# First past values loaded into the buffer of the turned states, the sample rows' root moved among the key copies, the second row tile loaded and turned within the first query products

### Which function is being tuned?

```python
h = rmsnorm(x, norm_mix)
q, k, v, z, dt_raw, xbc = split(h @ w_in)
q, k = partial_rope(rmsnorm(q)), partial_rope(rmsnorm(k))
att = dilated_attention_prompt(q, k, v)                          # prompt rows
att = dilated_attention_sample(q, k, v, win_k_past, win_v_past)  # sample rows: past keys and values
y_ssm, conv_state, ssm_state = ssm_branch(xbc, dt_raw, z, ...)   # ends in rmsnorm(y * silu(z), out_gain)
x = x + concat(att, y_ssm) @ w_out
x = x + memory_attend(rmsnorm(x), mem_k, mem_v, w_q, q_gain, w_o)
x = x + moe_ffn(rmsnorm(x), ...)                                 # 32 experts, 4 for each row
```

### What was edited?

Four edits. In the list of loads, `V0` takes buffer 4 (after the turned states) and `K3` buffer 2 (after `K0`); `Vold` comes ahead of `K3`, and the buffers of `wout0` and `wout1`, `mem0` and `mem1` are exchanged to match. The square and the root of the sample rows come after key copy 20 in place of 12, followed by an Exp of one column into a free place. The loads of the second and third row tiles and of the convolution state are issued behind the query weights. The second tile is turned after six of the eight products of the first query tile, and VectorE keeps the first tile's columns ahead of norming the second.

```diff
--- before.py
+++ after.py
@@ -53,11 +53,11 @@
          ("z", 3, 1, "proj_ready", 9), ("xbc0", 4, 1, "xbc_ready", 4), ("xbc1", 5, 1, "xbc_ready", 8),
          ("h0", 0, 1, "states_stored", 32), ("Kold", 1, NB, "scores_s_ready", 2), ("K0", 2, 1, "scores_s_ready", 1),
          ("K1", 3, 1, "scores_s_ready", 1), ("scratch", 4, 0, "y_carried_ready", 2), ("K2", 5, 1, "scores_s_ready", 2),
-         ("K3", 4, 1, "scores_s_ready", 2), ("V0", 2, 1, "att_rows_ready", 1), ("V1", 3, 1, "att_rows_ready", 1),
-         ("Vold", 0, NB, "att_rows_ready", 2), ("V2", 1, 1, "att_rows_ready", 2), ("V3", 5, 1, "att_rows_ready", 2),
-         ("wout0", 4, 1, "mixed_ready", 5), ("wout1", 2, 1, "mixed_ready", 5), ("wmk", 3, 1, "mkv_ready", 2),
+         ("V0", 4, 1, "att_rows_ready", 1), ("Vold", 0, NB, "att_rows_ready", 2), ("K3", 2, 1, "scores_s_ready", 2),
+         ("V1", 3, 1, "att_rows_ready", 1), ("V2", 1, 1, "att_rows_ready", 2), ("V3", 5, 1, "att_rows_ready", 2),
+         ("wout0", 2, 1, "mixed_ready", 5), ("wout1", 4, 1, "mixed_ready", 5), ("wmk", 3, 1, "mkv_ready", 2),
          ("wmv", 0, 1, "mkv_ready", 4), ("wmq", 1, 1, "mq_ready", 3), ("wmo", 5, 1, "mixed_ready", 10),
-         ("mem0", 4, 2, "att_rows_ready", 3), ("mem1", 2, 2, "att_rows_ready", 3),
+         ("mem0", 2, 2, "att_rows_ready", 3), ("mem1", 4, 2, "att_rows_ready", 3),
          ("mem2", 3, 2, "att_rows_ready", 4), ("mem3", 1, 2, "att_rows_ready", 4)]
 U = {unit[0]: i for i, unit in enumerate(UNITS)}
 
@@ -407,7 +407,7 @@
 
 
             pe.wait_ge(sem("consts_loaded"), 32)
-            transpose_rows(XN, (0, 1), 0)
+            transpose_rows(XN, (0,), 0)
 
             def turn_sample_rows():
 
@@ -429,6 +429,8 @@
                     if 2 * g + t == 5:
                         pe.wait_ge(sem("conv_state_kept"), 1)
                     for k in range(KT):
+                        if g == 0 and t == 0 and k == 6:
+                            transpose_rows(XN, (1,), 0)
                         last = mm(PS[:, 2 * g + t, :], hT[:, k, t * P:(t + 1) * P], w[:, k, :],
                                   start=k == 0, stop=k == KT - 1)
                     last.then_inc(sem("proj_ready"), 1)
@@ -1292,8 +1294,8 @@
             v.memset(small[:, 8:512], 0.0).then_inc(sem("small_cleared"), 1)
             dve.wait_ge(sem("consts_loaded"), 32)
             norm_rows(X, 0)
+            keep_columns(0, "norm_mix", (0,))
             norm_rows(X, 1)
-            keep_columns(0, "norm_mix", (0,))
             norm_rows(X, 2)
             keep_columns(0, "norm_mix", (1, 2))
             dve.wait_ge(sem("params_loaded"), 32)
@@ -2070,12 +2072,13 @@
             s.copy(HOUT, PS[:, 0, :].rearrange("p (c n) -> p c n", c=4)).then_inc(sem("state_rows_kept"), 1)
             keep_keys(4, 10)
 
-            keep_keys(10, 12)
+            keep_keys(10, 20)
             act.wait_ge(sem("y_gated"), 3)
             square_y(2)
             act.wait_ge(sem("y_squared"), 3)
             root(RS, SSQ, 512)
-            keep_keys(12, 22)
+            s.activation(sm(6, 1), cst("eps"), ACT.Exp)
+            keep_keys(20, 22)
 
             for g in range(2):
                 act.wait_ge(sem("max_ready"), 3 + g)
@@ -2353,9 +2356,6 @@
             sp.dma_start(X[:, 0, :], a["x_prompt"][0, 0:P]).then_inc(sem("x_first_loaded"), 16)
             sp.dma_start(CN[:, 0:P + 1], a["consts"][:, 0:P + 1]).then_inc(sem("consts_loaded"), 16)
             sp.dma_start(CP[:, :], a["col_params"]).then_inc(sem("consts_loaded"), 16)
-            sp.dma_start(X[:, 1, :], a["x_prompt"][0, P:SEQ]).then_inc(sem("x_loaded"), 16)
-            sp.dma_start(X[0:NTS, 2, :], a["x_sample"].rearrange("b t d -> (b t) d")).then_inc(sem("x_loaded"), 16)
-            sp.dma_start(SC[0:24], a["state_conv"].rearrange("l b i c -> (l b i) c")).then_inc(sem("state_conv_loaded"), 16)
             w_in = a["w_in"][0].rearrange("(k p) n -> p k n", p=P)
             in_col = dict(q=0, k=512, v=1024, z=1536, xbc0=2056, xbc1=2568)
 
@@ -2405,6 +2405,10 @@
                     continue
                 load(name)
                 if u == 0:
+                    sp.dma_start(X[:, 1, :], a["x_prompt"][0, P:SEQ]).then_inc(sem("x_loaded"), 16)
+                    sp.dma_start(X[0:NTS, 2, :], a["x_sample"].rearrange("b t d -> (b t) d")).then_inc(sem("x_loaded"), 16)
+                    sp.dma_start(SC[0:24], a["state_conv"].rearrange("l b i c -> (l b i) c")
+                                 ).then_inc(sem("state_conv_loaded"), 16)
                     sp.dma_start(CN[:, P + 1:NC], a["consts"][:, P + 1:]).then_inc(sem("params_loaded"), 16)
                     sp.dma_start(RP[:, :], a["row_params"].to_broadcast([P, NR])).then_inc(sem("params_loaded"), 16)
                 if u == 3:
```

### What did one profiled run look like?

The page is one execution under the profiler, slowest core; times in us unless marked ns, Lnnn a source line. Parts: engine busy times, 40 slices in busy tenths (PEclk is TensorE's granted clock), DMA queues, the critical chain, the costliest instruction groups (busy, mean ns, idle before and its releaser), DMA issues.

```text
span 1311.2 us, 16129 instructions
## 1 busy us (share of the span) xinstructions
PE 1256.5 (96%) x6658; PEld 532.0 (41%) x6658; DVE 409.3 (31%) x661; ACT 220.4 (17%) x464; POOL 26.5 (2%) x45
## 2 busy tenths in 40 slices
PE   6998988999999999999999999999999999999997
PEld 3467753455553333333333333333333333333332
DVE  1237951343442332222322222332222222222223
ACT  2116562224220110001110000110000011100000
POOL 0002310000000000000000000000000000000000
PEclk9989998999889999999999999999999999999999
DMA  9354069653969999999999999999999999999994
GB/s 346 133 181 180 2 234 395 257 200 101 405 234 395 429 427 427 427 427 427 429 427 427 428 428 427 428 427 427 428 427 426 430 427 427 428 427 426 429 427 181
DMA packets 54562, 470.78 MB, mean 359 GB/s; under 512 B 6321, under 2 KB 6577, under 8 KB 27876
## 3 DMA queue, kind: packets, MB, share of 16 engines
q1 hardware_dynamic: 52724, 463.69, 85.5%
q0 software_dynamic: 1776, 6.14, 1.4%
HBM read 463.94 MB, written 5.88 MB: 358 GB/s over the span
## 4 chain that ended last, share of the span: by engine, by line
PE 68%; DMA 19%; DVE 8%; ACT 2%; SPq 1%; issue 1%; DVEq 0%; ACTq 0%
PE PS L1121 25%; PE PS L1192 14%; DMA params<-in_w_gate_up 6%; PE PS L1100 6%; DMA arena<-in_w_gate_up 6%; DMA ring<-in_w_gate_up 6%; PE PS L432 4%; PE PS L461 3%; DVE arena L1853 2%; PE PS L816 2%; PE PS L777 2%; DVE arena L1851 1%; DVE arena L1848 1%; PE PS L1180 1%; ACT arena L2236 1%; PE PS L738 1%
## 5 line engine op out<-in xcount | busy, mean ns | idle before, releaser
L1121 PE MATMUL PS<-ring,arena 128*64 128x512 f32 x1376 | 312.2, 596 | 4.7 <-DMA ring<-in_w_gate_up 4.5
L1833 DVE TENSOR_TENSOR X<-X,PS 128x1024 f32<-128x1024 f32 (+1 forms) x99 | 120.3, 1217 | 538.9 <-PE PS L1100 538.9
L1121 PEld LDWEIGHTS PS<-ring,arena 128*64 128x64 f32 x1376 | 93.6, 136 | 212.6 <-issue 186.3
L1192 PE MATMUL PS<-ring,params 128*64 128x512 f32 x688 | 154.7, 597 | 0.0
L1121 PE MATMUL PS<-arena 128*64 128x512 f32 x496 | 113.3, 596 | 3.3 <-DMA arena<-in_w_gate_up 3.2
L1100 PE MATMUL PS<-arena 64*128 64x512 f32 x396 | 111.2, 640 | 0.9 <-ACT arena L2246 0.9
L2236 ACT ACTIVATE arena<-arena 128x512 f32<-128x512 f32 x32 | 20.1, 629 | 533.6 <-DVE arena L1848 533.6
L1192 PEld LDWEIGHTS PS<-ring,params 128*64 128x64 f32 x688 | 46.5, 137 | 104.3 <-issue 104.3
L1121 PEld LDWEIGHTS PS<-arena 128*64 128x64 f32 x496 | 34.0, 137 | 78.5 <-issue 68.1
L1848 DVE TENSOR_SCALAR arena<-PS 128x512 f32<-128x512 f32 x32 | 22.1, 692 | 134.3 <-PE PS L1121 134.3
L1145 PE MATMUL PS<-arena 128*128 128x256 f32 x256 | 63.8, 392 | 0.0
(11 more groups left out here) (342 smaller groups left out, 1107.7 us busy)
## 6 DMA issues: line engine op xcount, KB each, us to landing
ring<-in_w_gate_up SPq DMA_DIRECT2D x86, 2048.0 KB, 30.5
ring<-in_w_down SPq DMA_DIRECT2D x43, 2048.0 KB, 32.9
arena<-in_w_gate_up SPq DMA_DIRECT2D x31, 2048.0 KB, 32.4
arena<-in_w_down SPq DMA_DIRECT2D x11, 2048.0 KB, 31.2
params<-in_w_gate_up SPq DMA_DIRECT2D x11, 2048.0 KB, 31.3
params<-in_w_down SPq DMA_DIRECT2D x10, 2048.0 KB, 32.6
ring<-in_w_in SPq DMA_DIRECT2D x6, 2048.0 KB, 17.5
ring<-in_cache_win_k SPq DMA_DIRECT2D x4, 2048.0 KB, 8.8
```

What stands on the lines that cost most here:

```text
L1121: last = mm(PS[64 * half:64 * half + 64, GU_BANKS[nb], :], XT[i // GROUP][:, k, i % GROUP, :], w[:, k % 2, c:c + 512], start=False, stop=k ...
L1192: last = mm(PS[64 * half:64 * half + 64, DOWN, :], AT[:, k % 4, 64 * (k // 4):64 * (k // 4) + 64], w[:, k % 4, half * 512:(half + 1) * 512 ...
L1833: v.tensor_tensor(x, x, PS[0:n, b:b + 2, :], ALU.add).then_inc(sem("scatter_added"), 1)
```

### What were the times without the change?

| | |
|---|---|
| measured, median of 3 (lowest to highest) | 1313.47 us (1312.77 to 1316.18) |
| the profiled execution: its time, its span | 1313.37 us, 1311.2 us |
| PE, DVE, ACT busy | 96%, 31%, 17% |
| 0 to 15 us: PE busy, DMA | 4.84 us, 295 GB/s |
| 150 to 170 us: PE busy, DMA | 18.00 us, 112 GB/s |
| 170 to 190 us: PE busy, DMA | 16.33 us, 137 GB/s |
| 190 to 210 us: PE busy, DMA | 13.91 us, 395 GB/s |
| 210 to 230 us: PE busy, DMA | 19.88 us, 401 GB/s |
| 330 to 1280 us: PE busy, DMA | 930.82 us, 419 GB/s, DMA share 0.99 |

### Faster or slower?

Change in run time: +0.57%.

The changed kernel takes 1321.42 us (1320.69 to 1321.79) against 1313.26 us: ratio 1.0057, 95% interval 1.0044 to 1.0069. It is slower by 8 us; 1309.2 us was forecast.

The account below looks back on a forecast made before the run. The expert stage behind the mixer takes 950 of 1311 us at DMA share 0.99. From 1313.5 us, start (2) and root with values (2.2) were subtracted, giving about 1309.2 us, range 1306.0 to 1313.5.

Parts of the forecast that it names:

- when K3 lands: Behind Vold: states store lands about 186, Vold's issues take 5.1 us, K3 issued about 191, landing at 197 to 199.
- the value products follow without a wait: After the second scores: value products lose the 3.89 us wait and come at 206.5 to 208.5; with root, about 2.2 us.
- its worst case: K3 and V1 behind the states store land 4 us later, V2 and V3 follow, start's gain lost: 1314 us; slower 0.06.
- Root and table load: Sample root: TensorE's 2.06 us idle goes, an Exp load leaves the later chain; first scores 2 to 2.5 us earlier.
- Start: First query product: weights at about 11.5 us, 2.6 earlier, second tile normed long before six products; gain about 2 us.
- 736 KB at 295 GB/s: Start: bytes leaving the queue ahead of the query weights, about 2 us, partly overlapping 1.4 us of issues.
- the second tile's turns: Start: eight turns move from idle time into the first query products, about 0.6 us warm, as for the sample rows.
- That time ahead of the expert stage reaches the end: Expert weights load as earlier stages free their buffers, so time saved ahead should reach the end nearly whole.

Follow-up runs that it names:

- the extra turns: The whole change with the old list of loads, plus 16 unread turns of the first row tile into an unused PSUM bank; 1306.30 us against 1313.94, ratio 0.9940.

### Why was the prediction wrong?

**The cause: K3 was put behind a transfer that waits.** The new list issues V0 in K3's old turn and K3 only behind Vold. Vold's buffer is freed by the states store, so SyncE stood at Vold until 187.70 us, spent 5.1 us on its eight issues, and issued K3 at 192.85. K3 landed at 203.37, where TensorE had waited 9.28 us, and the second scores began 8.8 us later than before. This list alone, on the kernel before, cost 9.2 us (1323.16 against 1313.94); the rest of the change, without it, gained 4.3 us (1309.62). With K3 moved ahead of Vold in the same buffer the kernel took 1311.95 us, and K3 was issued at 183.90 and landed at 193.63. So of the 9.7 us of lateness between these two, 9.0 are issue time (2.1 of them because the first scores were done earlier in that execution), and 0.8 us is a longer transfer (10.47 against 9.69).

**The step that failed: when K3 lands.** The forecast saw the order, put K3's issue at 191 and its landing at 197 to 199, and let this eat only the gain of the moved root, so that the second scores would start about when they did. The issue was 2 us later, since the states store landed at 187.68 and not at 186; the transfer took 10.5 us where 6 to 8 were assumed. Even in the kernel before, issued when little else moved, K3 took 8.0 us. Here the last of Vold's 2 MB went ahead of it, and V1, another 2 MB, was issued 0.6 us behind it; the states store had landed, and so had the 1 MB of memory rows (issued at 181.85, 8.4 us to landing). The Trainium skill's page "DMA: Bandwidth & Descriptors", section "Queues, rings and completion order", says that on each DMA engine the descriptors of one issuing engine's row are consumed in ring order. No run here shows that the queue ahead made K3 slow: with the list alone, behind Vold too, the transfer took 9.74 us, and with Vold behind it 9.69. What these three transfers share is other loads of 2 MB in flight beside K3 (from 193 to 203 us the queues moved 383 GB/s, some 3.8 MB, nearly the size of K3 and V1); that this is what stretched them was not tested.

**The turns behind the wait ran slower.** The last 32 passes of key turns took 5.68 us after the wait, and 4.01 us with K3 ahead of Vold, where K3 came 1.67 us late. The granted clock was 0.70 in the 7 us behind the wait, so for a part of that time the lower level of 1.2 GHz, against 1.00 with K3 ahead of Vold. TensorE had been nearly idle for 10 us (1.09 us busy). The page "TensorE: Matmul & The Clock Gate" of the Trainium skill, section "Part 1: The HAM clock gate", says that the array falls to 1.2 GHz when idle and is lifted to 2.4 GHz by activity; the trace agrees. This term of about 1.7 us was not in the sum.

**A term that was left out: V2 and V3 hang on the second scores.** The forecast had the value products follow without a wait. The first ones did (214.56). The second ones need V2 and V3, whose buffers hold Kold and K2 until the second scores are done; they went out at 214.64 and 215.05, and the later one landed 12.3 us after its issue, which made a wait of 5.46 us, behind which the products took 6.31 us in place of 4.50. So the wait that was to go came back two steps later: from the second scores to the output projection it is 25.0 us, and 24.6 before. The queue moved 3 GB/s from 210 to 215 us. With K3 ahead of Vold the same transfer took 12.4 us and made a wait of 3.87 us. The forecast named a late K3 with V2 and V3 behind it as its worst case, but with 4 us, against 8.8 us on the second scores.

**Root and table load: right in kind, its size up to the first scores not shown.** The 2.06 us pause went, and with the Exp table load out of the later chain a second pause, 2.10 us among the key turns, shrank to 0.69. That the first scores came out 0.9 us early from a start 1.5 us late does not measure this: with the old root and a start as late (the list alone) they came out 1.6 us early. Counted from the first key turns behind 159 us, the first scores begin 19.8 us later with the new root and 20.7 with the old one in that kernel, a gain of 0.8 us where 2 to 2.5 were forecast; with the pause gone, the second states products wait for VectorE and take 2.11 us in place of 1.14. In the change:

```profile
176.01 0.29 PEld L679 LDWEIGHTS PS<-arena 32*128 32x128 f32 x2 [0.69 <-DVE ring L1529]
```

Only against the profiled execution of the kernel before (22.2 us) is the gain 2.4 us: there TensorE ran at a mean granted clock of 0.59 behind the pause (174 to 178 us; 1.00 with the list alone), and the states products took 2.09 us:

```profile
175.74 2.09 PE L677 MATMUL PS<-arena 32*128 32x512 f32 x8
```

With the new list the second scores begin at 209.79 with the new root and start and 209.95 without, so nothing of either reaches them; by the medians 1.7 us are left (1321.42 against 1323.16), and where was not found.

**Start: not settled.** A gain of 2 us was forecast, from query weights 2.6 us earlier, at about 11.5. In the change's profile they ended the wait at 13.52, 0.5 us earlier, and the second tile began 1.5 us later. With the old list and with K3 ahead of Vold, and the same start, they landed at 11.6 and 11.8 (9.5 and 9.7 us after their issue, against 11.3 in the change), as forecast, and the products began at 12.03, when VectorE had the first tile's columns ready; with the extra turns they landed at 12.4. Two terms of the sum were a little off: 736 KB at 295 GB/s are 2.5 us and not 2, and the second tile's turns took 0.87 us and not 0.6, which was read from the turns of the sample rows' smaller tile. But the unchanged start varies as much as the forecast gain: its second tile began at 24.1 us in one execution and 25.6 in another, since the same 16 passes took 8.93 and 10.18 us; the new start began it at 25.6, 22.8, 23.5 and, with the extra turns, 23.4. Nor does a lead hold: in the execution that began at 25.6 with the old start, the 176 passes from some 80 us on took 37.2 us, against 38.7 before, and by 118 us it was level. A gain of about 1 us is likely and not shown.

**That time ahead of the expert stage reaches the end: right, in the wrong direction.** The output projection came 9.1 us later and the span grew by 7.7.

### What carries over to other kernels?

An issue queue with waits is a line: a transfer put behind one that waits for a store inherits that wait and the issue time of everything in front. Before moving a load into idle queue time, ask what takes its old turn, by when that is needed, and which later loads its user frees; an early load gains nothing if the next ones hang on the same products. Edits that share a stretch should be timed one at a time: here a gain of 4.3 us was hidden under the loss of a reordered list of loads. And two profiled executions of one kernel should be compared before a gain of 1 or 2 us is read from single ones.

### What did the runs show of the hardware that was not expected?

The same start of the same code gave the second query tile at 24.1 and 25.6 us in two executions, and kernels that differ little spread over 1.1 to 6.3 us between runs (1320.69 to 1321.79 with the whole change, 1307.49 to 1313.75 with K3 ahead of Vold). Part of this is TensorE's clock: the same 176 passes from some 80 us on took 38.7 us in four profiled executions (mean granted clock from 70 to 100 us 0.89) and 37.2 in two (0.94), though no edit touches them. One VectorE product of 128 x 1024 took 1.2 us in five executions, and 2.78 us in the sixth (everything but the list), where it began 0.2 us behind the start of a GpSimd product of 1.90 us. Sixteen turns whose result nobody reads went with a kernel 3.3 us faster, though not where they stand: the second query tile began no earlier, and the first scores 2.6 us earlier.
